# Hybrid attention layer on 8 cores: GB's projection behind K7, tanh gates, w_out's halves in swapped slots, its low parts on VectorE

## The diff under test

GB moves from between K5 and K6 to behind K7, with the turn of the normed K7 in its middle, and into PSUM bank 7. The gates are made as half of (1 + tanh(z/2)) z in place of sigmoid(z) z: ScalarE runs Tanh with half the row's factor as its scale, and the half factor is multiplied in where the gate is scaled by the softmax's reciprocal sum. The halves of w_out change slots (WO0 to slot 1 behind K, WO1 to slot 0 behind GB). Their lo parts are made on VectorE: WO0 around the K7 chain, WO1 in steps 4 to 7 of the attention loop. ScalarE's order before the loop is changed too, so that K7's root comes ahead of the first Exp.

```diff
-SLOT = {... "WO0": 0, "WO1": 1}
-BEFORE = {... "WO0": "GB", "WO1": "K"}
-PROJ = ["K0", "SM", "K1", "QA", "K2", "QB", "K3", "GA", "K4", "K5", "GB", "K6", "K7"]
+SLOT = {... "WO0": 1, "WO1": 0}
+BEFORE = {... "WO0": "K", "WO1": "GB"}
+PROJ = ["K0", "SM", "K1", "QA", "K2", "QB", "K3", "GA", "K4", "K5", "K6", "K7", "GB"]
-BANK = {... "GB": 6}
+BANK = {... "GB": 7}
 # GpSimd
             mask_c(6)
-            split_out_lo("WO0")
             mask_c(7)
-            split_out_lo("WO1")
 # ScalarE
-                nc.scalar.activation(dst, ps[:, BANK[name], :], ACT.Sigmoid,
-                                     scale=x_r[:, NT + REV:NT + REV + 1]).then_inc(s_sig, 1)
+                nc.scalar.activation(dst, ps[:, BANK[name], :], ACT.Tanh, scale=half_xr).then_inc(s_sig, 1)
-            act.wait_ge(s_gate, 1)
-            sigmoid(1, "GB", sig)
             store_gate_T(0)
             nc.scalar.activation(warm, x_r[:, 0:1], ACT.Sqrt)
-            split_hi("WO0", range(4))
             square("K6")
             store_turned("K5")
             root("K6")
+            split_hi("WO0", range(3))
+            square("K7")
+            store_turned("K6")
+            root("K7")
+            nc.scalar.activation(warm, x_r[:, 0:1], ACT.Exp)
             exp_scores(0)
-            nc.scalar.activation(warm, x_r[:, 0:1], ACT.Sqrt)
-            square("K7")
+            exp_scores(1)
+            store_turned("K7")
+            split_hi("WO0", [3])
             store_probs(0)
-            root("K7")
-            store_turned("K6")
+            tanh(1, "GB", sig_b)
             store_y_hi(0)
-            store_turned("K7")
-            nc.scalar.activation(warm, x_r[:, 0:1], ACT.Exp)
-            exp_scores(1)
 # VectorE
                 nc.vector.scalar_tensor_tensor(
-                    out=gate[:, :], in0=ps[:, BANK[name], :], scalar=x_r[...], in1=sig,
-                    op0=ALU.mult, op1=ALU.mult).then_inc(s_gate, 1)
+                    out=gate[:, :], in0=sig_b if i else sig_a, scalar=1.0, in1=ps[:, BANK[name], :], op0=ALU.add, op1=ALU.mult).then_inc(s_gate, 1)
             scaled("K5")
-            set_gates(1, "GB", gate_b)
...
+            split_out_lo("WO0", range(2))
             sum_squares("K7")
             scaled("K7")
             store_turned_lo("K6")
             bias_scores(1)
+            split_out_lo("WO0", [2])
             store_turned_lo("K7")
+            scale_gate(0)
+            split_out_lo("WO0", [3])
+            scale_gate(1)
+            set_gates(1, "GB", gate_b)
             bias_scores(2)
             store_y_lo(0)
-            scale_gate(0)
-            scale_gate(1)
             for s in range(3, NH + 3):
...
+                if 4 <= s < 8:
+                    split_out_lo("WO1", [s - 4])
 # TensorE
-            own("GB")
             turn_gate(0)
             keys(6)
             turn_normed("K5")
...
             scores(0)
             keys(7)
-            turn_probs(0)
             turn_normed("K6")
             scores(1)
-            turn_normed("K7")
+            own("GB", lambda: turn_normed("K7"))
+            turn_probs(0)
+            scores(2)
             weigh(0)
-            for s in range(2, NH + 3):
+            for s in range(3, NH + 3):
```

More of the change, by code:

```diff
@@ L53 @@
 CHUNKS = ["V", "K", "SM", "QA", "QB", "GA", "GB", "WO0", "WO1"]
-SLOT = {"V": 0, "K": 1, "SM": 0, "QA": 0, "QB": 0, "GA": 0, "GB": 0, "WO0": 0, "WO1": 1}
-BEFORE = {"SM": "V", "QA": "SM", "QB": "QA", "GA": "QB", "GB": "GA", "WO0": "GB", "WO1": "K"}
-PROJ = ["K0", "SM", "K1", "QA", "K2", "QB", "K3", "GA", "K4", "K5", "GB", "K6", "K7"]
+SLOT = {"V": 0, "K": 1, "SM": 0, "QA": 0, "QB": 0, "GA": 0, "GB": 0, "WO0": 1, "WO1": 0}
+BEFORE = {"SM": "V", "QA": "SM", "QB": "QA", "GA": "QB", "GB": "GA", "WO0": "K", "WO1": "GB"}
+PROJ = ["K0", "SM", "K1", "QA", "K2", "QB", "K3", "GA", "K4", "K5", "K6", "K7", "GB"]
 NORMED = ["K0", "KA", "K1", "QA", "K2", "QB", "K3", "K4", "K5", "K6", "K7"]
-BANK = {"SM": 2, "QA": 3, "QB": 5, "GA": 2, "GB": 6}
+BANK = {"SM": 2, "QA": 3, "QB": 5, "GA": 2, "GB": 7}
 LOW, HIGH, REV = 0, 1, 2
@@ L171, in hybrid_layer @@
         own_ms = columns(3 * NT)
+        half_xr = columns(1)
         ss, rt, rs = columns(NH), columns(NH), columns(NH)
@@ L180, in hybrid_layer @@
         gate_T, y_T = (h_spare[:, i, 5, 1, :].rearrange("p (j c) -> p j c", j=NP) for i in range(2))
-        sig = place("sig", [P, WID], F32, r_n + 6144)[:, :]
+        sig_a = place("sig_a", [P, WID], F32, r_n + 6144)[:, :]
+        sig_b = h_spare[:, 0, 7, 1, :]
         x_res = w_raw[:, 0:2, :]
@@ L204, in hybrid_layer @@
         s_wolo = sem("w_out_lo_set")
-        s_pick, s_own, s_xms, s_xrt, s_xr = (sem("x_own_picked"), sem("x_own_masked"), sem("x_mean_set"),
-                                             sem("x_root"), sem("x_rstd"))
+        s_pick, s_own, s_xms, s_xrt, s_xr, s_hxr = (sem("x_own_picked"), sem("x_own_masked"), sem("x_mean_set"),
+                                                    sem("x_root"), sem("x_rstd"), sem("x_half_rstd"))
         s_sq0, s_sq1, s_acc = sem("x_half0_squared"), sem("x_half1_squared"), sem("x_squares_added")
@@ L225, in hybrid_layer @@
         s_gT, s_gc = sem("gate_turned"), sem("gate_T_set")
-        s_sig, s_gate = sem("gate_sigmoid"), sem("gate_set")
+        s_sig, s_gate = sem("gate_tanh"), sem("gate_set")
         s_S, s_L, s_E = sem("b_scores"), sem("b_biased"), sem("b_exp")
@@ L253, in used_no @@
         def used_no(chunk, pair):
-            return 3 * ["V", "SM", "QA", "QB", "GA", "GB", "K"].index(chunk) + pair + 1
+            return 3 * ["V", "SM", "QA", "QB", "GA", "K", "GB"].index(chunk) + pair + 1
         def chunk_done(chunk):
@@ L446, in mask_c @@
                 nc.gpsimd.tensor_tensor(rows, rows, mask[:, :, :], ALU.add).then_inc(s_cm, 1)
[L448 to L453, removed]
             for i in range(6):
@@ L559, in store_turned, with tanh @@
                     nc.scalar.copy(hT_hi[:, int(name[1]), 0:NP, :], src).then_inc(s_thi, 1)
-            def sigmoid(i, name, dst):
+            def tanh(i, name, dst):
+                act.wait_ge(s_hxr, 1)
                 act.wait_ge(s_proj, proj_no(name))
-                nc.scalar.activation(dst, ps[:, BANK[name], :], ACT.Sigmoid,
-                                     scale=x_r[:, NT + REV:NT + REV + 1]).then_inc(s_sig, 1)
+                nc.scalar.activation(dst, ps[:, BANK[name], :], ACT.Tanh, scale=half_xr).then_inc(s_sig, 1)
             act.wait_ge(s_ones, 1)
@@ L643, in _ @@
             act.wait_ge(s_cw, 16)
-            sigmoid(0, "GA", sig)
+            tanh(0, "GA", sig_a)
             split_hi("GB", range(2, 4))
@@ L757, in x_rstd, with half_x_rstd @@
                 nc.vector.reciprocal(x_r[:, tiles], x_rt[:, tiles]).then_inc(s_xr, 1)
+            def half_x_rstd():
+                dve.wait_ge(s_xr, 2)
+                nc.vector.tensor_scalar(half_xr, x_r[:, NT + REV:NT + REV + 1], 0.5, None, ALU.mult).then_inc(s_hxr, 1)
             def store_v(t):
@@ L794, in split_lo @@
                                             ALU.subtract).then_inc(s_wlo, 1)
+            def split_out_lo(chunk, pairs):
+                for pair in pairs:
+                    ks, s = slice(2 * pair, 2 * pair + 2), SLOT[chunk]
+                    dve.wait_ge(s_whi, split_no(chunk, pair))
+                    nc.vector.tensor_tensor(w_lo[s][:, ks, :], w_raw[:, ks, :], f32(w_hi[s][:, ks, :]),
+                                            ALU.subtract).then_inc(s_wolo, 1)
             def sum_squares(name):
@@ L884, in _ @@
             x_rstd(1, slice(NT, NX))
+            half_x_rstd()
             dve.wait_ge(s_vd, NT)
@@ L960, in set_gates @@
                 nc.vector.scalar_tensor_tensor(
-                    out=gate[:, :], in0=ps[:, BANK[name], :], scalar=x_r[:, NT + REV:NT + REV + 1], in1=sig,
-                    op0=ALU.mult, op1=ALU.mult).then_inc(s_gate, 1)
+                    out=gate[:, :], in0=sig_b if i else sig_a, scalar=1.0, in1=ps[:, BANK[name], :], op0=ALU.add, op1=ALU.mult).then_inc(s_gate, 1)
             sum_squares("K4")
@@ L972, in _ @@
             g = gate_a[:, :].rearrange("p (n d) -> p n d", n=NH)
-            nc.vector.tensor_tensor(g, g, rd_a.rearrange("p j r -> p (j r)").unsqueeze(2).to_broadcast([P, NH, HD]),
-                                    ALU.mult).then_inc(s_ga, 1)
+            nc.vector.scalar_tensor_tensor(out=g, in0=g, scalar=half_xr,
+                                           in1=rd_a.rearrange("p j r -> p (j r)").unsqueeze(2).to_broadcast([P, NH, HD]),
+                                           op0=ALU.mult, op1=ALU.mult).then_inc(s_ga, 1)
             sum_squares("K5")
@@ L988, in bias_scores @@
                     dve.wait_ge(s_Oa, 1)
-                    dve.wait_ge(s_gate, 2)
+                    dve.wait_ge(s_gate, 1)
                 elif u:
@@ L1025, in scale_gate @@
                     g = gate_b[:, p * P:(p + 1) * P].rearrange("p (r d) -> p r d", r=2)
```

(8 more changed lines are left out.)

## The program it belongs to

```python
h = rms_norm(x, norm_gain[layer])
proj = jnp.einsum('bsd,de->bse', h, w_in[layer])
qa, ka, va, ga, qb, kb, vb, gb, fb = jnp.split(proj, SPLITS, axis=-1)
qa, ka = rms_norm(qa, ...), rms_norm(ka, ...)      # per head of 64
ya = window_attention(qa, ka, va, sinks, rel_bias_table)      # group A
qb, kb = rms_norm(qb, ...), rms_norm(kb, ...)
log_f = jax.nn.log_sigmoid(fb + b_forget)
yb = forgetting_attention(qb, kb, vb, log_f)                  # group B, causal, all keys
y = jnp.concatenate([ya * jax.nn.silu(ga), yb * jax.nn.silu(gb)], axis=-1)
x = x + jnp.einsum('bse,ed->bsd', y, w_out)
```

## Baseline

| | us |
|---|---|
| time, median of 3 runs | 185.33 (185.19 to 186.2) |
| time of the profiled execution | 185.01 |
| its span, slowest core | 183.3 (others 182.0 to 182.9) |
| busy TensorE / VectorE / ScalarE / GpSimd | 171.6 / 118.1 / 115.3 / 49.8 |
| busy, core 3, 140 to 145 us: TensorE / VectorE / ScalarE / GpSimd | 3.50 / 2.29 / 4.02 / 4.41 |
| busy, core 3, 150 to 165 us: TensorE / VectorE / ScalarE / GpSimd | 14.83 / 10.43 / 12.52 / 8.69 |

### One profiled run, no edit

The page is one execution under the profiler, slowest core; times in us unless marked ns, Lnnn a source line. Parts: engine busy times, 40 slices in busy tenths (PEclk is TensorE's granted clock), DMA queues, the critical chain, the costliest instruction groups (busy, mean ns, idle before and its releaser), DMA issues.

```text
span 183.3 us, 3193 instructions; the slowest of 8 cores (182.0 to 183.3 us)
## 1 busy us (share of the span) xinstructions
PE 171.6 (94%) x1206; PEld 150.0 (82%) x1206; DVE 118.1 (64%) x229; ACT 115.3 (63%) x204; POOL 49.8 (27%) x35
## 2 busy tenths in 40 slices
PE   7499989999999999999999999999999699998990
PEld 7499979999999898888788987868888477887880
DVE  0366278989799933896795939992205786855411
ACT  3487497920393588626878799951899789760300
POOL 2830000039500002000000707550279505851000
PEclk9999999999999999999999999999999999999998
DMA  4999899960018193056659797799025750110003
GB/s 98 206 300 268 228 278 299 335 216 14 5 18 212 25 272 164 0 207 252 225 156 200 253 266 148 218 304 284 23 72 104 219 181 0 38 80 4 0 0 116
DMA packets 12446, 28.82 MB, mean 157 GB/s; under 512 B 1320, under 2 KB 3856, under 8 KB 11152
## 3 DMA queue, kind: packets, MB, share of 16 engines
q1 hardware_dynamic: 12432, 28.64, 54.4%
HBM read 28.07 MB, written 0.56 MB: 156 GB/s over the span
## 4 chain that ended last, share of the span: by engine, by line
PE 26%; DMA 21%; DVE 19%; ACT 17%; issue 9%; SPq 4%; DVEq 0%; ACTq 0%
DMA w_raw<-w_main_in 11%; PE ps L1127 7%; DMA xs<-xT_in 7%; DVE w_lo L793 7%; ACT w_hi L501 6%; PE ps L1074 5%; PE ps L1076 4%; PE ps L1075 4%; DMA w_raw<-w_sm_in 3%; PE ps L1070 3%; PE ps L1320 3%; SPq L321 2%; DVE xs L783 2%; DVE small L801 2%; SPq L351 2%
## 5 line engine op out<-in xcount | busy, mean ns | idle before, releaser
L501 ACT CAST w_hi<-w_raw 128x1024 fp32r<-128x1024 f32 (+1 forms) x32 | 30.4, 989 | 14.8 <-DVE x_sq L787 9.1
L1127 PE MATMUL ps<-vf_hi,hT_hi 128*128 128x256 f32 (+1 forms) x128 | 35.6, 287 | 3.3 <-ACT vf_hi L467 2.3
L1127 PE MATMUL ps<-vf_hi,hT_lo 128*128 128x256 f32 (+1 forms) x128 | 35.1, 283 | 0.0
L1127 PE MATMUL ps<-vf_lo,hT_hi 128*128 128x256 f32 (+1 forms) x128 | 35.0, 282 | 0.0
L793 DVE TENSOR_TENSOR w_lo<-w_raw,w_hi 128x1024 fp32r<-128x1024 f32 (+1 forms) x24 | 27.1, 1168 | 8.2 <-ACT w_hi L501 8.0
L1127 PEld LDWEIGHTS ps<-vf_hi,hT_hi 128*128 128x128 f32 x128 | 23.6, 189 | 4.3 <-ACT vf_hi L467 2.5
L1074 PE MATMUL ps<-w_hi,hT_hi 128*128 128x512 f32 x64 | 25.5, 399 | 0.0
L1076 PE MATMUL ps<-w_hi,hT_lo 128*128 128x512 f32 x64 | 25.0, 391 | 0.0
L1075 PE MATMUL ps<-w_lo,hT_hi 128*128 128x512 f32 x64 | 24.9, 389 | 0.0
L1127 PEld LDWEIGHTS ps<-vf_hi,hT_lo 128*128 128x128 f32 x128 | 23.6, 188 | 0.0
L1127 PEld LDWEIGHTS ps<-vf_lo,hT_hi 128*128 128x128 f32 x128 | 23.6, 188 | 0.0
(11 more groups left out here) (166 smaller groups left out, 353.5 us busy)
## 6 DMA issues: line engine op xcount, KB each, us to landing
w_raw<-w_main_in SPq DMA_DIRECT2D x10, 1024.0 KB, 7.2
xs<-xT_in SPq DMA_DIRECT2D x16, 256.0 KB, 8.6
w_raw<-w_out_in SPq DMA_DIRECT2D x4, 1024.0 KB, 8.9
vf_raw<-w_vf_in SPq DMA_DIRECT2D x8, 260.0 KB, 8.3
h_spare<-c_rows_dram SPq DMA_DIRECT2D x8, 256.0 KB, 9.0
kv_raw<-xqT_in SPq DMA_DIRECT2D x2, 512.0 KB, 13.8
w_raw<-w_sm_in SPq DMA_DIRECT2D x2, 512.0 KB, 5.2
h_spare<-c_rows_dram SPq DMA_DIRECT2D x8, 128.0 KB, 7.6
```

The lines of the kernel that those rows point to most:

```text
L501: nc.scalar.copy(w_hi[SLOT[chunk]][:, ks, 0:c], w_raw[:, ks, 0:c]).then_inc(s_whi, 1)
L1127: mm = nc.tensor.matmul(dst, (hT_hi, hT_hi, hT_lo)[term][:, t, k, :], (vf_hi, vf_lo, vf_hi)[term][:, k, cols_v], start=(k == 0 and term == ...
```

## Forecast, written ahead of the run

The prediction took TensorE to bound the kernel. From 185.33 us it took off 1.5 for K7's wait and added 0.8 for a nearly full VectorE, giving 184.6 us, range 183.0 to 186.6.

## Measured

Run time went up by 0.58%.

| | before | after |
|---|---|---|
| time, median of 18 runs each, us | 185.71 | 186.64 |
| ratio to before | | 1.0058 (95%: 1.0039 to 1.0076) |
| time of the profiled execution, us | 185.01 | 187.06 |
| its span, slowest core, us | 183.3 (core 3) | 185.3 (core 5) |
| busy TensorE / VectorE / ScalarE / GpSimd, us | 171.6 / 118.1 / 115.3 / 49.8 | 172.9 / 124.0 / 109.7 / 29.6 |

A forecast was written before the change was run, and what follows sets the result against it.

The forecast's parts named there:

- TensorE bounds the kernel, the change takes no matmul away and can only win back waits: From 95 us to the last matmul TensorE hardly stops; its largest wait is 1.50 us, so only waits can be won.
- The 1.5 us wait ahead of the turn of the normed K7 goes, covered by scores and 12 matmuls of GB: Ahead of K7's turn, scores(1) and half of GB, about 2.7 us of matmuls, cover the wait; the whole 1.5 us goes.
- The table loads that go lie off TensorE's path: On ScalarE, Tanh between two Exps probably drops further table loads of 1.28 us, which lie off TensorE's path.
- The low parts of w_out's first half fall where VectorE has room: VectorE's splits of WO0, 1.17 us each, fall where it has room.
- GB's gate and the third bias start the loop in a row on VectorE, but TensorE has two units in hand: At the attention loop's start, VectorE does gate and bias in a row, while TensorE has two units in hand.
- VectorE gets 4.7 us more work in a stretch that it nearly fills, and that costs 0.8 us: In steps 4 to 7, WO1's splits bring VectorE to 13.4 of 13.7 us; late biases and copies cost 0.8 us.
- The way to a slower kernel that the prediction named: Each of four WO1 splits delays a bias or copy TensorE needs, 3.5 us in all, giving 187.3 us.
- The chance of 0.19 for a slower kernel: For the whole kernel, the chance given to a time slower by over 0.5%: 0.19.

## Review

### Why the prediction was wrong

The forecast was 184.6 us, faster than 185.33, in a range of 183.0 to 186.6. It took 186.64 us (median of 18; ratio to the time before 1.0058, interval 1.0039 to 1.0076).

- "TensorE bounds the kernel, the change takes no matmul away and can only win back waits": right for the gain. The loss too is all waits of TensorE, new ones that the change brought.
- "The 1.5 us wait ahead of the turn of the normed K7 goes, covered by scores and 12 matmuls of GB": right. The turn now starts 1.06 us after the scaled K7 is ready. The term was sized too small: the stretch from K4's turn to step 3 of the attention loop became 1.85 us shorter. Counted from start to start the wait had cost 1.68 us, and K7's turn and the two pieces of work behind it took 0.17 us more than they do now.
- "The table loads that go lie off TensorE's path": they fell from 12 to 7 of 1.28 us on ScalarE, 6.4 us less in all, and the 1.68 and 0.17 us leave nothing for them. K7's chain did become shorter, 3.05 us from the start of K7's last matmul to the scaled K7 where it was 3.40, as the load no longer stands ahead of its square. But the turn now comes 4.11 us behind that matmul, so by these numbers the old chain would have been covered as well; that was not run.
- "The low parts of w_out's first half fall where VectorE has room": borne out. The stretch from K4's turn to step 3, where they are made, takes 22.59 us with them on VectorE and 22.59 us in a run with all the low parts on GpSimd.
- "GB's gate and the third bias start the loop in a row on VectorE, but TensorE has two units in hand": right; with only the second half's low parts back on GpSimd the waits ahead of scores are 0.2 us.
- "VectorE gets 4.7 us more work in a stretch that it nearly fills, and that costs 0.8 us": this is the step that failed. The cost was 3.14 us, and the reason another. The prediction added busy time to busy time and asked if it fits. It never asked what each low part waits for. In steps 4 to 6 ScalarE makes the high part only behind that step's Exp, the Exp waits for that step's bias on VectorE, and the low part stands in VectorE's order ahead of the next bias. Bias 1.26, Exp 1.15, high part 1.06 and low part 1.14 us thus became one closed round of 4.61 us, where before the same two biases, of steps 5 and 6, stood 3.19 us apart. VectorE was idle for 1.3 to 1.4 us ahead of each of these three low parts, so it was not full: over 150 to 165 us it was busy for 10.54 us, 0.1 more than before, while TensorE's busy time fell from 14.82 to 11.24 us.

The main cause of the measured loss is therefore that closed round. It was shown from three sides. With the four low parts one step later, on the same engine and with the same work, the kernel took 183.14 us, 0.984 of the time before, and VectorE was busy for 11.68 us of the 15 from 150 to 165 us. With them back on GpSimd the changed kernel took 183.49 us (one run). With them moved to VectorE in the same steps of the kernel before, and nothing else changed, it took 1.016 times as long and its waits ahead of scores rose from 0.2 to 3.7 us.

The way to a slower kernel that the prediction named, each low part in front of something that TensorE needs and 3.5 us of delay in all, had the size of the waits right (3.5 us). That was in part luck. It had them as four delays of a low part's length; they were three waits, of 1.6, 1.4 and 0.5 us, and what held a bias up in the round was 1.14 us of low part and 1.39 us of VectorE waiting for ScalarE ahead of it. The chance of 0.19 for a slower kernel was low for what stood in the diff: the order of instructions decided it.

The sum in hindsight: 1.85 us won, 3.14 us lost, 1.3 us slower; the runs gave 1.1.

### What to carry to other kernels

Before an operation is put into an engine's in-order stream, write down what it waits for and what stands right behind it; if what it waits for is itself behind that engine's last result, the latencies close to a round, and the loop can go no faster than that round, however idle the engines are. In a software-pipelined loop, look whether the consumer of another engine's work can stand one step behind its producer: here one index, s - 5 for s - 4, was worth 2% of the kernel (0.984 of the time before in place of 1.006). And a sum of busy times can show that something does not fit, never that it does.

### What the runs showed of the hardware

The low parts of w_out are not quite free on GpSimd either. GpSimd takes 2.4 us for one, and the two small VectorE operations below, with both inputs in SBUF, that started meanwhile ended only when GpSimd's did. In the kernel before, GpSimd and then VectorE (timelines, core 3):

```profile
155.97 2.40 POOL L452 TENSOR_TENSOR w_lo<-w_raw,w_hi 128x1024 fp32r<-128x1024 f32 x1 [0.33 <-ACT w_hi L501]
...
163.48 2.38 POOL L452 TENSOR_TENSOR w_lo<-w_raw,w_hi 128x1024 fp32r<-128x1024 f32 x1 [2.21 <-ACT w_hi L501]
```

```profile
155.38 1.23 DVE L994 CUSTOM_DVE_ANT_1 prob_high<-ps,h_spare 128x1024 f32<-128x1024 f32 x1 [1.09 <-PE ps L1076]
...
157.02 1.49 DVE L1026 TENSOR_TENSOR gate_b<-gate_b,small 128x128 f32<-128x128 f32 x1
...
163.63 2.38 DVE L1005 TENSOR_TENSOR yT_lo<-h_spare,yT_hi 128x128 fp32r<-128x128 f32 x1 [1.74 <-ACT yT_hi L681]
```

The gate's product, 0.29 us when alone, takes 1.49 us and ends at 158.51, just behind GpSimd's end at 158.37; the low part of y, 0.29 us for this shape in the kernel with w_out's low parts on VectorE a step later, takes 2.38 us and ends at 166.01, behind GpSimd's 165.86. The bias at 155.38, one input in PSUM and one in SBUF, overlapped GpSimd's operation and kept its 1.23 us. The Trainium skill says so in SBUF — State Buffer, "Who interferes with whom": a VectorE instruction with two SBUF inputs contends with a GpSimd instruction that reads SBUF, and the later one to start is blocked until the first has ended. The trace agrees, by the two pairs of ends above. The 2.38 us are what TensorE waited for when it stood 0.5 us ahead of turned probabilities in the kernel before: the copy of turned probabilities stood behind them. In the changed kernel with the second half's low parts back on GpSimd the wait of 0.5 us is there again; with them on VectorE a step later the same operation takes 0.29 us and the wait is gone. That is 0.5 of the 0.76 us between the two from step 3 to the last matmul (31.70 and 30.94 us).

Each table load of ScalarE took 1.28 us, and the Trainium skill gives the same for the load alone (ScalarE: Activation LUTs, "What ACT_TABLE_LOAD costs"). The drain of some 1.4 us that this section of the Trainium skill adds to a switch is not in this trace, and the measurement decides: in the kernel before, the load at 140.30 us starts 0.02 us behind the end of the operation ahead of it, and the next one starts at 141.59. Under "Table sets: the hidden batching unit" that page of the Trainium skill puts tanh in the set of exp, and the trace agrees: the Tanh of GB's gate, between two Exps, brought no load, where the sigmoid had brought one at 128.84 us.
